# The low part of a weight tile in four GpSimd instructions instead of one

## The diff under test

In `take_lo` of `linear` the one subtraction over a tile's `size` columns becomes four subtractions over a quarter each (512 columns of 2048, 352 of 1408). The semaphore is raised by the last of the four. What is computed is the same.

```diff
                         slot = slot_of(j)
-                        nc.gpsimd.tensor_tensor(w_lo[:, slot, 0:size], stage[:, slot, 0:size],
-                                                w_hi[:, slot, 0:size].bitcast(F32), ALU.subtract)\
-                            .then_inc(lo_ready, 1)
+                        for quarter in range(4):
+                            part = slice(size * quarter // 4, size * (quarter + 1) // 4)
+                            last = nc.gpsimd.tensor_tensor(w_lo[:, slot, part], stage[:, slot, part],
+                                                           w_hi[:, slot, part].bitcast(F32), ALU.subtract)
+                        last.then_inc(lo_ready, 1)
```

## What the kernel has to compute

```python
for layer in range(DEPTH):
    h_lat = modulate(rms_norm(x, norm_g[layer, 0]), m_lat[0], m_lat[1])
    h_ctx = modulate(rms_norm(ctx, norm_g[layer, 0]), m_ctx[0], m_ctx[1])
    y_ctx, y_lat = even_mixer(...) or odd_mixer(...)      # h @ w_in ... @ w_out
    x = x + m_lat[2] * y_lat
    x = x + m_lat[5] * swiglu(modulate(rms_norm(x, norm_g[layer, 1]), m_lat[3], m_lat[4]),
                              ffn_w_in[layer], ffn_w_out[layer])
...
def odd_mixer(...):
    p = split_parts(h_lat @ w_in, ODD_PARTS)
    pc = project_parts(h_ctx, w_in, ODD_PARTS, ['k', 'v'])
...
def swiglu(h, w_in, w_out):
    gate, up = jnp.split(h @ w_in, 2, axis=-1)
    return (jax.nn.silu(gate) * up) @ w_out
```

## Where the time went without the edit

| what | value |
|---|---|
| time, median of 3 | 3099.55 us (3096.37 to 3100.83) |
| time of the profiled execution | 3085.75 us, span 3083.9 us, mean granted clock 0.961 |
| TensorE matmul busy | 2858.8 us, 93% |
| VectorE busy | 1327.7 us, 43% |
| ScalarE busy | 1019.1 us, 33% |
| GpSimd busy | 1094.9 us, 36%, 541 instructions |
| L420, shared_w_lo | 111 instructions, 481.8 us |
| L420, ret_w_lo | 15 instructions, 70.1 us |

### Its profile

How to read it: one execution, slowest core, us unless ns; L and a number is a source line. 1 busy time by engine, 2 the same in 40 slices (tenths; PEclk the granted TensorE clock), 3 DMA queues, 4 the chain that set the end, 5 groups by cost and what they waited for, 6 DMA issues and landing times. The chain is left out here.

```text
span 3083.9 us, 38600 instructions
## 1 busy us (share of the span) xinstructions
PE 2858.8 (93%) x15568; PEld 2350.8 (76%) x15568; DVE 1327.7 (43%) x1950; ACT 1019.1 (33%) x1534; POOL 1094.9 (36%) x541
## 2 busy tenths in 40 slices
PE   6889887789999999899999989999899999999998
PEld 3767776668888888779867768888678877886686
DVE  7866655571163116442066236411364555204523
ACT  3235544232211210522244322222334343325432
POOL 1221222112232222554386334444353454241342
PEclk9989988799999999999999999999899999999999
DMA  6400100221143114332342225332210111121121
GB/s 242 149 28 15 48 28 1 109 79 67 64 152 109 54 65 147 116 124 96 109 131 96 94 102 198 136 109 82 84 69 29 42 41 54 43 103 55 48 89 69
DMA packets 48533, 268.10 MB, mean 87 GB/s; under 512 B 5632, under 2 KB 6912, under 8 KB 27776
## 3 DMA queue, kind: packets, MB, share of 16 engines
q1 hardware_dynamic: 48384, 266.02, 24.6%
HBM read 263.90 MB, written 2.10 MB: 86 GB/s over the span
## 5 line engine op out<-in xcount | busy, mean ns | idle before, releaser
L420 POOL TENSOR_TENSOR shared_w_lo<-stage,shared_w_hi 128x2048 fp32r<-128x2048 f32 (+1 forms) x111 | 481.8, 4341 | 972.1 <-ACT shared_w_hi L391 972.1
L582 POOL TENSOR_TENSOR shared_w_lo<-stage,shared_w_hi 128x512 fp32r<-128x512 f32 (+2 forms) x233 | 298.3, 1311 | 614.1 <-ACT shared_w_hi L574 614.1
L391 ACT CAST shared_w_hi<-stage 128x2048 fp32r<-128x2048 f32 (+1 forms) x111 | 193.9, 1748 | 281.8 <-PE f_acc L484 183.2
L906 DVE TENSOR_TENSOR ffn_hidden<-f_acc,ffn_gate 128x512 f32<-128x512 f32 x66 | 37.7, 599 | 397.1 <-PE f_acc L484 389.1
L484 PE MATMUL f_acc<-norm_b_lo,shared_w_hi 128*128 128x512 f32 (+1 forms) x672 | 173.9, 340 | 0.0
L484 PE MATMUL f_acc<-norm_b_hi,shared_w_hi 128*128 128x512 f32 (+1 forms) x672 | 173.9, 340 | 0.0
L484 PE MATMUL f_acc<-ffn_hi,shared_w_hi 128*128 128x512 f32 (+1 forms) x528 | 159.7, 357 | 1.7 <-DVE ffn_lo L910 1.7
L484 PE MATMUL f_acc<-ffn_lo,shared_w_hi 128*128 128x512 f32 (+1 forms) x528 | 159.6, 356 | 0.0
L896 ACT CAST ffn_hi<-ffn_hidden 128x768 f32 (+3 forms) x44 | 32.0, 728 | 335.7 <-DVE ffn_hidden L906 335.7
L649 PE MATMUL two_acc<-norm_f_hi,shared_w_hi 128*128 128x512 f32 (+1 forms) x312 | 129.4, 415 | 9.6 <-DVE norm_f_lo L778 9.0
L574 ACT CAST shared_w_hi<-stage 128x1024 fp32r<-128x1024 f32 (+2 forms) x117 | 114.7, 1023 | 54.2 <-PE last_acc L649 43.8
(11 more groups left out here) (611 smaller groups left out, 6955.1 us busy)
## 6 DMA issues: line engine op xcount, KB each, us to landing
stage<-in_w_f0i SPq DMA_DIRECT2D x22, 1024.0 KB, 4.9
stage<-in_w_f1i SPq DMA_DIRECT2D x22, 1024.0 KB, 4.9
stage<-in_w_rv SPq DMA_DIRECT2D x16, 1024.0 KB, 4.9
mod_slots_a<-in_w_mod SPq DMA_DIRECT2D x24, 512.0 KB, 6.1
stage<-in_w_rqk SPq DMA_DIRECT2D x12, 1024.0 KB, 4.9
mod_slots_f<-in_w_mod SPq DMA_DIRECT2D x24, 512.0 KB, 3.6
mod_slots_e<-in_w_mod SPq DMA_DIRECT2D x24, 512.0 KB, 5.6
stage<-in_w_dqkv SPq DMA_DIRECT2D x12, 1024.0 KB, 4.9
```

Of the source, the lines that this page charges most:

```text
L391: nc.scalar.copy(w_hi[:, slot, 0:size], stage[:, slot, 0:size]).then_inc(hi_ready, 1)
L420: nc.gpsimd.tensor_tensor(w_lo[:, slot, 0:size], stage[:, slot, 0:size], w_hi[:, slot, 0:size].bitcast(F32), ALU.subtract)\
L582: last = nc.gpsimd.tensor_tensor(w_lo[:, index % 2, part], stage[:, index % 2, part], w_hi[:, index % 2, part].bitcast(F32), ALU.subtract)
L906: last = nc.vector.tensor_tensor(hidden[:, s:s + m], res[1][:, b, 0:m], gate[:, s:s + m], ALU.mult)
```

## Measured

The kernel needs nearly the same time, 0.48% less.

| | median | range | executions |
|---|---|---|---|
| before | 3097.23 us | 3092.05 to 3100.83 | 8 |
| after | 3081.95 us | 3076.5 to 3089.75 | 8 |

The ratio is 0.9952, with a 95% interval of 0.9939 to 0.9965: 15 us faster. That is outside of the predicted range, and more than three times the predicted 4.5 us.

The account below looks back on a forecast made before the run. The prediction took TensorE to bound nearly all of the linears touched. Its terms, -5 (ckv1 waits) -1 (clock) +1.5 (first block) = -4.5 us, gave 3095.0 us, between 3088 and 3102 us.

Parts of the forecast that it names:

- TensorE bounds the feed-forward stages and the change does nothing there: Feed-forward stages: TensorE has no idle time to give back, low parts are made well before wanted; no effect.
- A quarter takes 1.25 us, four take 5.0 us: GpSimd's subtraction: four quarters back to back take 5.0 us against 4.6 us whole, costing 0.4 us a tile.
- It matters in one place: Only in ckv1 would shorter VectorE waits behind GpSimd matter: at most about 1.3 us behind a quarter.
- In the first block splitting only changes the order and costs 1.5 us: First block: VectorE works without a gap, so four tiles at 0.4 us more add about 1.5 us.
- 5 us back in ckv1 (the retention's context values) and 1 us from the clock: ckv1: of TensorE's 7.0 us of waits 5 us return, plus 1 us from the clock those gaps cost.
- the way to the slower side: ckv1 and first block's end: low parts stretched some 2 us a tile, TensorE waits; 3107 us; chance of slower 0.11.
- Named terms: ckv1 waits -5 us, clock there -1 us, first block's extra subtraction time +1.5 us; sum -4.5 us.

Follow-up runs that it names:

- three groups one at a time: Quarters against the kernel before's whole tiles: aq and akv alone, ratio 1.0002; ckv0 and ckv1 alone, 1.0013; everywhere but those four linears, 0.9998.
- the one with quarters elsewhere: Against the kernel before: whole tiles in aq, akv, ckv0, ckv1, rg and f1i0, quarters in all other linears; 3092.93 us, ratio 0.9988.

## Looking back

### Why the prediction was wrong

The prediction was 3095.0 us, 4.5 us less than the 3099.55 us measured then, in a range of 3088 to 3102 us. The change measured 3081.95 us against 3097.23 us, ratio 0.9952, and 0.9954 when measured again.

**The main cause of the measured outcome.** A VectorE instruction with several SBUF inputs that meets a GpSimd subtraction waits until that instruction ends: 5.72 us instead of 1.28 us for one of the modulation products behind a whole tile, about 2.1 us behind a quarter. The prediction had this mechanism, but saw it matter in one place only. In five places TensorE's path ran through such a wait, and all five got shorter: the norm ahead of the first linear by 2.4 us, the first two linears by 2.3 us, the retention's context linears by 2.0 us, the start of the retention's gate linear by 2.5 us and the start of layer 1's first output linear by 2.1 us (each the mean of two profiles of before against the mean of two of after, between the same matmuls). That is 11.3 us; 0.6 us more lies between the context linears and the gate linear, and 0.3 us was given back behind the gate linear's start. That the gain comes from the linears at these places is shown by two complementary kernels: with quarters in these six linears alone the kernel took 3081.26 us, ratio 0.9951; with quarters in all the others alone 3092.93 us, ratio 0.9988 with an interval from 0.997 to 1.0006, at the same mean granted clock of 0.9591. That the 11.3 us reach the end of the program undiminished is not shown (see the sum below).

**"TensorE bounds the feed-forward stages and the change does nothing there": nearly right.** No gap of TensorE closed in the feed-forward of layer 0 (558.2 us before, 558.1 us after). But where layer 1's first input linear ends, TensorE waited 1.7 us for a VectorE instruction that stood in line behind a modulation product. That product had waited 2.0 us for its weights, whose load is issued once VectorE has done an earlier product, and the earlier one had taken 3.18 us instead of 1.29 us beside a subtraction. That gap is gone.

**"A quarter takes 1.25 us, four take 5.0 us": right.** Undisturbed tiles of four quarters took 5.03 to 5.06 us.

**"It matters in one place": the step that failed first.** It matters in five. The prediction looked at the waits of the context values alone and put every other linear behind the first block at nothing. TensorE's list of waits before had the other two behind VectorE in plain sight:

```profile
PE ret_p_scores L484 <- DVE ret_qk L2351: 2.2, 1, 2.2
...
PE f_acc L484 <- DVE ffn_lo L910: 1.7, 1, 1.7
```

In both, the instruction named was late because VectorE had stood behind a subtraction, in the second by way of a load. In the gate linear two products took 9.49 us where two take 1.4 us, beside two tiles that GpSimd ran back to back in 10.03 us. The two places gained 4.6 us.

**"In the first block splitting only changes the order and costs 1.5 us": wrong in sign, the largest miss.** It gained 4.7 us. I had treated the two engines' exclusive time as a fixed sum. It is not, for two reasons that the trace shows. Half of the gain is at the first norm: its reciprocal, an instruction with one input, does not wait for GpSimd at all (in ckv1 one of 3.35 us runs through under a subtraction of 4.63 us). Before, a product met a whole tile ahead of it:

```profile
31.13 4.67 POOL L420 TENSOR_TENSOR shared_w_lo<-stage,shared_w_hi 128x2048 fp32r<-128x2048 f32 x1 [30.68 <-ACT shared_w_hi L391]
...
31.72 5.16 DVE L1071 CUSTOM_DVE_ANT_0 mod_product_a<-mod_slots_a,conds_a,small 128x1024 f32<-128x1024 f32 x1
...
38.51 4.94 DVE L772 RECIPROCAL norm_rstd<-norm_rstd 128x768 f32<-128x768 f32 x1
```

After, that product and the next get in between the quarters, the reciprocal starts earlier, and the last quarters run beneath it:

```profile
31.77 6.90 POOL L422 TENSOR_TENSOR shared_w_lo<-stage,shared_w_hi 128x512 fp32r<-128x512 f32 x4 [31.32 <-ACT shared_w_hi L391]
...
36.62 4.94 DVE L774 RECIPROCAL norm_rstd<-norm_rstd 128x768 f32<-128x768 f32 x1
```

The other half is in the backlog of products behind it: each piece costs VectorE 0.2 to 0.5 us less than the piece lasts alone (4.6 us whole against a wait of 4.2 to 4.4 us, 2.4 us a half against 1.95 us, 1.25 us a quarter against 0.87 us), so more pieces save more. That GpSimd begins its next piece in the short pause that VectorE leaves between two products fits this, but no run tested it. A tile cost VectorE 4.2 to 4.4 us whole, 3.9 us in halves, 3.5 us in quarters; three tiles make 2.6 us, of which 2.3 us reached TensorE. VectorE ended last in that block, and TensorE waited for it: 8.5 us before, 5.8 us after.

The Trainium skill, page "SBUF — State Buffer", section "Who interferes with whom", says that VectorE and GpSimd share a port pair under an exclusive lock which the one that starts first keeps for the whole instruction, that one with two SBUF inputs contends with a GpSimd instruction that reads SBUF, and that one with at most one SBUF input, outside the 2-port perf modes, does not. With both, this case's traces agree: 5.72 us against 1.28 us for the product, 3.35 us for the reciprocal beside a subtraction and without one.

**"5 us back in ckv1 (the retention's context values) and 1 us from the clock": the mechanism was right, the size was not.** The 5.6 us behind ScalarE's copies went, as forecast. But TensorE's waits for low parts rose from 1.2 to 5.2 us, because a tile's four quarters with VectorE's instructions let in between took 6.6 us instead of 4.6 us. The net was 2.0 us between two profiles of each kernel, and 3.0 us between the means of all six profiles with whole tiles there and all four with quarters, some of which hold more time at half of TensorE's clock; the 1 us from the clock cannot be told apart in that. The prediction had named the stretching, 2 us a tile, as the way to the slower side. It was real, and of the size named in ckv1. In the first block it was larger (7.96 to 8.99 us for three tiles that took 4.60 to 5.12 us whole), but TensorE had no wait for low parts there.

**The sum.** Named terms -5 -1 +1.5 = -4.5 us; measured by places -2.0, -4.7, and -4.6 us in the two that were missing: -11.3 us. The medians differ by 15.3 us, and by 11.7 us when measured again. That they stand near 11.3 us is in part luck, as the clock moves terms of the same size both ways. Against it: the work between the first linears and layer 0, which the change hardly touches, took 551 us on the mean of six profiles with whole tiles in the first linears and 557 us on that of four with quarters there, all four above all six; in its middle the granted clock was 0.75 before and 0.71 after. For it: over 85 executions of the kernel before the mean span was 3093.2 us at a mean granted clock of 0.9578, over 20 of the changed kernel 3080.4 us at 0.9597. Setting each span to one clock (an estimate: span + 3085 us x (clock - 0.96)) leaves 7.1 us of the 12.8 us between them; the other 5.7 us go with the mean clock. A stretch at half of TensorE's clock in which TensorE waits anyhow costs nothing, so this split is rough and need not agree with the one by places. Why the changed kernel was granted more on the mean, and less in that one stretch, is open; so the closed waits are shown, and their share of the 12 to 15 us is not.

### What to carry to other kernels

Where GpSimd and VectorE both read several SBUF inputs, the length of one GpSimd instruction is the length of a wait that can fall on any VectorE instruction: cut it where a chain through VectorE ends on the critical path, and expect GpSimd's own result to come later, by the VectorE work let in. Go through TensorE's whole list of waits, down to 1.5 us, and for each one behind VectorE look on the timeline whether the instructions ahead of it were longer than their like; small waits in several places were closed by this change, and stretches at half of TensorE's clock further on took back part of them. To time effects of 3 us in 3090 us, put the places together: three groups one at a time gave intervals wider than the effect, two complementary kernels decided it.

### What the runs showed of the hardware that was not expected

**Two paces of the same matmuls.** In the feed-forward of layer 0 (768 tokens, TensorE busy all the time, granted clock 1.00 from 700 to 1220 us) the same 3065 matmuls took 544.0 us (543.6 to 544.2 us) in nine profiles, those of before and after among them, and 534.0 and 533.8 us in two others, the one with quarters everywhere but in aq, akv, ckv0 and ckv1, and the one with quarters elsewhere. The page's line for one group in the latter and in the first profile of before:

```profile
L487 PE MATMUL f_acc<-norm_b_hi,shared_w_hi 128*128 128x512 f32 (+1 forms) x672 | 171.4, 336 | 0.0
```

```profile
L484 PE MATMUL f_acc<-norm_b_hi,shared_w_hi 128*128 128x512 f32 (+1 forms) x672 | 173.9, 340 | 0.0
```

Starts of successive matmuls lie 230 and 117 ns apart at the quick pace, and 232 to 241 and 113 to 120 ns in a repeating pattern at the other. Each profile kept one pace through the whole stretch. Both quick ones had quarters in this linear, but so had the two profiles of after, which did not show it; what chooses the pace is open. It moved these two profiles by 10 us, and no other column of the table shows it.

**A matter of 0.2 us decides who waits.** With halves a VectorE product started 0.22 us ahead of GpSimd and took its 1.28 us; before, with GpSimd first by 0.59 us, the same one took 5.16 us.
